# A decoder block on eight cores: each core's 64 tokens taken as four runs of 16, and attention cut to the keys a run can see

### Which function is being tuned?

```python
D_MODEL, SEQ, N_HEADS, HEAD_DIM = 1024, 512, 8, 64      # V_DIM = 128
PEER_HEADS, N_KEYS, PEER_TOPK = 8, 128, 16              # 16384 experts

xn = rms_norm(h, norm1_g)
b, c, u, q, k, v, g_conv, g_attn = split(xn @ w_in)
y_conv = (b * causal_dwconv3(c * u)) @ w_out_conv
# attention: two maps per head, every token looks at the keys up to its own position
s = einsum('bhmqd,bhmkd->bhmqk', rope(q), rope(k)) * HEAD_DIM ** -0.5
p = softmax(where(kpos <= qpos, s, NEG_INF))
o = einsum('bhqk,bhkd->bhqd', p[:, :, 0] - lam * p[:, :, 1], v)
y_attn = (rms_norm(o, subln_g) * (1 - lam_init)) @ w_out_attn
h = h + (sigmoid(g_conv) * y_conv + sigmoid(g_attn) * y_attn) @ w_o
# experts: 16 of 16384 for each token and head, rows of two tables gathered
xn = rms_norm(h, norm2_g)
experts, gates = top_k of the sums of (xn @ w_q) against keys1 and keys2
act = gelu(einsum('btd,bthkd->bthk', xn, u_tab[experts])) * gates
out = rms_norm(h + einsum('bthk,bthkd->btd', act, v_tab[experts]), final_norm_g)
```

### Which lines change?

A core now owns 16 tokens of each quarter of the sequence. A quarter's queries (8 heads x 16 tokens, one map) form a tile of 128 rows whose keys are the quarters up to its own: 128, 256, 384 and 512 wide. The tiles are taken narrowest first; each has buffers of its own instead of two and four shared ones. The score matmuls go from 16 of 64 rows and 64 stationary columns, 512 wide, to 32 of 128 rows and 32 stationary columns (zeros fill the rows of the other head), as wide as their quarter sees; transposes go from 16 to 10, and each matmul of `rows_under` covers the columns of the quarters that see the block of x. The token order interleaves, so the token copies on GpSimd are twice as many, the two tokens ahead of each run come by a transfer of their own with their own factors, and two masks are needed.

```diff
-EXT = OWN + HALO
+BLOCKS = 4
+RUN = OWN // BLOCKS
+BEFORE = BLOCKS * HALO
...
+WIDTHS = [(b + 1) * P for b in range(BLOCKS)]
...
-PAIRS = H // 2
+PAIRS = BLOCKS
...
+        def own_queries(hh):
+
+            rows = slice(hh * HD, (hh + 1) * HD)
+            return qT[rows].rearrange("p j h b t -> p (j h b) t")[:, :, hh * RUN:(hh + 1) * RUN]
+
+        def turned_queries(hh):
+
+            return bank[hh * HD:(hh + 1) * HD, 7].rearrange("p (n t) -> p n t", t=RUN)
+
+        def own_at(b):
+
+            return b % 2 * RUN
+
+        def pair_tile(n):
+
+            b = PAIR_ORDER[n // 2]
+            at = 2 * sum(WIDTHS[:b]) + n % 2 * WIDTHS[b]
+            return prob[:, at:at + WIDTHS[b]]
...
-                        sp.wait_ge(s_mm, KT // 2)
+                        sp.wait_ge(s_mm, KT)
...
+            sp.dma_start(xT_halo[:], x_halo).then_inc(halo_in, 16)
...
-                pool.tensor_copy(xT_own[:, c], xT_raw[:, c, 0:EXT]).then_inc(own_turned, 1)
-            pool.wait_ge(own_turned, DC)
-            pool.wait_ge(x_in[0], 16)
-            for n in range(SETS * QUARTERS):
-                k, g = n // QUARTERS, n % QUARTERS
-                if n:
-                    pool.wait_ge(own_copied, n)
-                pool.tensor_copy(h_sb[at_quarter(g), k], x_sb[k * TQ:(k + 1) * TQ, 0, g * QW:(g + 1) * QW])\
-                    .then_inc(own_copied, 1)
-            pool.wait_ge(own_copied, SETS * QUARTERS)
+                blocks = xT_raw[:, c].rearrange("p (a t) -> p a t", a=2)
+                runs = xT_own[:, c].rearrange("p (a e t) -> p a e t", a=2, e=2)
+                for e in range(2):
+                    at = e * P + own_at(e)
+                    pool.tensor_copy(runs[:, :, e], blocks[:, :, at:at + RUN]).then_inc(own_turned, 1)
+            pool.memset(qT[:], 0.0).then_inc(qT_zero, 1)
+            pool.wait_ge(own_turned, 2 * DC)
+            pool.wait_ge(qT_zero, 1)
+            for at, e in enumerate((1, 0)):
+                for n in range(SETS * QUARTERS):
+                    k, g = n // QUARTERS, n % QUARTERS
+                    if g == 0:
+                        pool.wait_ge(x_in[2 * k + e], 16)
+                    if at or n:
+                        pool.wait_ge(own_copied, at * SETS * QUARTERS + n)
+                    rows = own_at(e) + RUN
+                    pool.tensor_copy(h_sb[g * TQ:g * TQ + rows, k], x_sb[0:rows, 2 * k + e, g * QW:(g + 1) * QW])\
+                        .then_inc(own_copied, 1)
+            pool.wait_ge(own_copied, 2 * SETS * QUARTERS)
...
+            pool.wait_ge(mask_made, 2)
+            pool.wait_ge(k_ready, KT)
+            pool.memset(mask_odd[:, 0:T - P], 0.0).then_inc(mask_made, 1)
+            for to, at, n in ((RUN, 0, RUN), (0, RUN, RUN), (2 * RUN, 2 * RUN, P - 2 * RUN)):
+                pool.tensor_copy(mask_odd[:, T - P + to:T - P + to + n], mask_sb[:, T - P + at:T - P + at + n])\
+                    .then_inc(mask_made, 1)
...
-            copy(qT[:].rearrange("p h j t -> p j h t"),
-                 bank[:, 7].rearrange("p (j h t) -> p j h t", j=J, h=2)).then_inc(qT_ready, 1)
+            act.wait_ge(qT_zero, 1)
+            copy(own_queries(0), turned_queries(0)).then_inc(qT_ready, 1)
 
             def exp(t):
 
                 act.wait_ge(max_ready, t + 1)
-                if t >= 4:
-                    act.wait_ge(pT_mm, t // 2 - 1)
-                act.activation(prob[:, t % 4], ms[:, t % 2], ACT.Exp, scale=HD ** -0.5, bias=nmax[:, t:t + 1],
+                act.activation(pair_tile(t), pair_tile(t), ACT.Exp, scale=HD ** -0.5, bias=nmax[:, t:t + 1],
                                accum_out=zsum[:, t:t + 1]).then_inc(exp_done, 1)
 
-            def pT_split(p):
-
-                act.wait_ge(pT_mm, p + 1)
-                copy(pT_hi[:, :, p * P:(p + 1) * P], turned(6 + p % 2)).then_inc(pT_hi_done, 1)
+            def pT_split(n):
+
+                b = PAIR_ORDER[n]
+                act.wait_ge(pT_mm, n + 1)
+                copy(pT_hi[:, 0:b + 1, b * P:(b + 1) * P], turned(6 + n % 2)[:, 0:b + 1]).then_inc(pT_hi_done, 1)
...
-                copy(pxT[:, c], bank[:, c % 2], scale=g1[:, c:c + 1]).then_inc(px_ready, 1)
+                copy(pxT[:, c].rearrange("p (h b t) -> p b h t", h=H, b=BLOCKS),
+                     bank[:, c % 2].rearrange("p (b h t) -> p b h t", h=H, b=BLOCKS), scale=g1[:, c:c + 1]).then_inc(px_ready, 1)
...
+            dve.wait_ge(halo_in, 16)
+            own.after(v.tensor_tensor(xT_halo[:], xT_halo[:], g1.unsqueeze(2).to_broadcast([P, DC, BEFORE]), ALU.mult))
+            dve.wait_ge(rs_mm, 2)
+            v.tensor_tensor(xT_halo[:], xT_halo[:], bank[:, 6, 0:BEFORE].unsqueeze(1).to_broadcast([P, DC, BEFORE]), ALU.mult)\
                 .then_inc(own_ready, 1)
+            for e in range(2):
+                runs = xT_own[:].rearrange("p c (a e t) -> p c a e t", a=2, e=2)[:, :, :, e]
+                at = e * P + own_at(e)
+                rs_own = bank[:, 7].rearrange("p (a t) -> p a t", a=2)[:, :, at:at + RUN]
+                v.tensor_tensor(runs, runs, rs_own.unsqueeze(1).to_broadcast([P, DC, 2, RUN]), ALU.mult).then_inc(own_ready, 1)
...
-                dve.wait_ge(s_mm, t // 4 * 2 + t % 2 + 1)
-                if t >= 2:
-                    dve.wait_ge(exp_done, t - 1)
-                own.after(v.tensor_tensor_reduce(ms[:, t % 2], bank[:, SCORE_BANKS[t % 4]], mask_sb[:], 1.0, LOW, ALU.add,
-                                                 ALU.max, accum_out=smax[:, t:t + 1]))
+                b = PAIR_ORDER[t // 2]
+                mask = mask_odd if b % 2 else mask_sb[:]
+                dve.wait_ge(s_mm, t + 1)
+                own.after(v.tensor_tensor_reduce(pair_tile(t), bank[:, SCORE_BANKS[t % 4], 0:WIDTHS[b]], mask[:, T - WIDTHS[b]:T],
+                                                 1.0, LOW, ALU.add, ALU.max, accum_out=smax[:, t:t + 1]))
...
-                first, second = prob[:, t % 4], prob[:, t % 4 + 1]
+                first, second = pair_tile(t), pair_tile(t + 1)
...
-            def pT_rest(p):
-
-                cols = slice(p * P, (p + 1) * P)
-                dve.wait_ge(pT_hi_done, p + 1)
-                v.tensor_tensor(pT_lo[:, :, cols], turned(6 + p % 2), pT_hi[:, :, cols].bitcast(F32), ALU.subtract)\
-                    .then_inc(pT_lo_done, 1)
+            def pT_rest(n):
+
+                b = PAIR_ORDER[n]
+                cols = slice(b * P, (b + 1) * P)
+                dve.wait_ge(pT_hi_done, n + 1)
+                v.tensor_tensor(pT_lo[:, 0:b + 1, cols], turned(6 + n % 2)[:, 0:b + 1], pT_hi[:, 0:b + 1, cols].bitcast(F32),
+                                ALU.subtract).then_inc(pT_lo_done, 1)
...
+            dve.wait_ge(qT_mm, 1)
+            dve.wait_ge(qT_zero, 1)
+            v.tensor_copy(own_queries(1), turned_queries(1)).then_inc(qT_ready, 1)
...
+            row_max(0)
             for p in range(PAIRS):
-                row_max(2 * p)
                 row_max(2 * p + 1)
+                if p < PAIRS - 1:
+                    row_max(2 * p + 2)
                 difference(p)
...
+                pe.wait_ge(const_in, 16)
+                for b in range(TB):
+                    last = pe.matmul(bank[:, 6, 0:BEFORE], rs_1[:, b:b + 1].to_broadcast([P, P]), halo_pick[:, b],
+                                     start=b == 0, stop=b == TB - 1)
...
-            def head_rows(hh):
-                return slice(hh * HD, (hh + 1) * HD)
-
-            def scores(t):
-
-                if t == 0:
+            def scores(n):
+
+                if n == 0:
                     pe.wait_ge(k_ready, KT)
-                    pe.wait_ge(qT_ready, 1)
-                if t >= 4:
-                    pe.wait_ge(max_ready, t - 1)
-                for tile, at in ((t, (0, 1)), (t + 2, (1, 0))):
-                    for hh in range(2):
-                        last = pe.matmul(bank[head_rows(at[hh]), SCORE_BANKS[tile % 4]],
-                                         qT[head_rows(hh), tile // J, tile % J], kT[head_rows(hh), tile],
-                                         start=True, stop=True)
-                last.then_inc(s_mm, 1)
-
-            def turn_prob(p):
-                pe.wait_ge(diff_ready, p + 1)
-                if p >= 2:
-                    pe.wait_ge(pT_lo_done, p - 1)
-                turn(6 + p % 2, prob[:, 2 * p % 4 + 1]).then_inc(pT_mm, 1)
+                    pe.wait_ge(qT_ready, 2)
+                b = PAIR_ORDER[n]
+                for m in range(2):
+                    t = 2 * n + m
+                    if t >= 4:
+                        pe.wait_ge(max_ready, t - 3)
+                    for heads in range(H // 2):
+                        tile = 2 * heads + m
+                        last = pe.matmul(bank[at_quarter(heads), SCORE_BANKS[t % 4], 0:WIDTHS[b]],
+                                         qT[:, tile % J, tile // J, b], kT[:, tile, 0:WIDTHS[b]], start=True, stop=True)
+                    last.then_inc(s_mm, 1)
+
+            def turn_prob(n):
```

(127 more changed lines are left out.)

42 lines of the change are left out of this document (21 added, 21 removed).

### What does the profiler show before the change?

One profiled execution on the slowest core, in us unless ns is written; L12 is line 12 of the kernel. 1 busy time (PEld: TensorE's weight loads), 2 busy tenths in 40 slices (PEclk: granted clock), 3 DMA queues, 4 the chain that ended last, 5 costly groups with the idle time before them and its releaser, 6 DMA issues.

```text
span 400.3 us, 4876 instructions; the slowest of 8 cores (393.9 to 400.3 us)
## 1 busy us (share of the span) xinstructions
PE 266.7 (67%) x1890; PEld 136.8 (34%) x1890; DVE 198.8 (50%) x505; ACT 100.8 (25%) x192; POOL 94.3 (24%) x99
## 2 busy tenths in 40 slices
PE   7899999999998999895978532333611333213444
PEld 3688252645233777452334310111200111001211
DVE  2739924252276000525445199999843444533553
ACT  3786904242045611210121401111000000001212
POOL 3257000000000000001570327272834542330000
PEclk9988889999898999998596958555656565656555
DMA  7999995999999999996899999999999999999991
GB/s 221 315 342 334 332 350 179 295 328 322 320 323 339 336 341 341 342 341 225 277 317 341 345 336 345 331 340 344 333 325 333 341 333 347 341 339 338 341 314 77
DMA packets 19662, 126.73 MB, mean 317 GB/s; under 512 B 2452, under 2 KB 2836, under 8 KB 5304
## 3 DMA queue, kind: packets, MB, share of 16 engines
q0 software_dynamic: 9504, 67.11, 49.5%
q1 hardware_dynamic: 9416, 58.27, 43.4%
q10 hardware_dynamic: 720, 1.05, 1.0%
HBM read 126.17 MB, written 0.26 MB: 316 GB/s over the span
## 4 chain that ended last, share of the span: by engine, by line
PE 43%; DMA 24%; DVE 17%; issue 7%; ACT 5%; POOL 3%; POOLq 0%; ACTq 0%; DVEq 0%
DMA uv_first<-in_experts,expert 11%; DMA uv_first<-in_experts,last_rows 10%; PE bank L1170 9%; PE bank L1386 9%; DVE junk_d L1099 7%; PE bank L1191 5%; PE bank L1192 4%; PE bank L1193 4%; DMA ring<-in_k_first 2%; PE bank L1186 2%; PE bank L1361 2%; POOL uv L490 2%; DVE ms L880 1%; PE bank L1462 1%; PE bank L1221 1%
## 5 line engine op out<-in xcount | busy, mean ns | idle before, releaser
L490 POOL DMA_INDIRECT ring<-in_experts,expert x26 | 30.1, 1157 | 176.9 <-DVE expert L1055 149.3
L1386 PE MATMUL bank<-ring,spread 128*32 128x256 f32 x208 | 24.6, 628 | 44.7 <-DVE spread L1110 44.7
L1170 PE MATMUL bank<-ring,xT_own 128*64 128x512 f32 x192 | 47.9, 649 | 0.0
L1099 DVE CUSTOM_DVE_ANT_0 junk_d<-ring,xd 128x1024 bf16<-128x1024 f32 x26 | 31.8, 1224 | 23.9 <-DMA ring<-in_experts,expert 22.6
L749 ACT ACTIVATE hid<-dots,rs 128x4 f32<-128x4 f32 (+2 forms) x20 | 5.9, 296 | 129.0 <-DVE dots L1099 129.0
L1386 PE MATMUL bank<-home,spread 128*32 128x256 f32 x96 | 11.2, 628 | 27.9 <-DVE spread L1110 27.9
L1386 PEld LDWEIGHTS bank<-ring,spread 128*32 128x32 f32 x208 | 8.7, 166 | 58.6 <-DVE spread L1110 50.3
L563 ACT ACTIVATE k_rot<-bank 32x512 f32<-32x512 f32 x32 | 18.8, 589 | 20.3 <-PE bank L1193 16.1
L1170 PEld LDWEIGHTS bank<-ring,xT_own 128*64 128x64 f32 x192 | 13.8, 146 | 28.9 <-issue 28.9
L1099 DVE CUSTOM_DVE_ANT_0 junk_d<-home,xd 128x1024 bf16<-128x1024 f32 x12 | 14.7, 1224 | 15.1 <-DMA home<-in_experts,expert 14.8
L490 POOL DMA_INDIRECT home<-in_experts,expert x12 | 14.2, 1187 | 32.9 <-PE bank L1386 30.5
(11 more groups left out here) (247 smaller groups left out, 539.7 us busy)
## 6 DMA issues: line engine op xcount, KB each, us to landing
ring<-in_weights SPq DMA_DIRECT2D x40, 1024.0 KB, 14.6
late<-in_weights SPq DMA_DIRECT2D x4, 1024.0 KB, 26.9
home<-in_weights SPq DMA_DIRECT2D x4, 1024.0 KB, 17.4
x_sb<-in_x_tok SPq DMA_DIRECT2D x4, 512.0 KB, 17.0
uv_home<-in_weights SPq DMA_DIRECT2D x2, 1024.0 KB, 20.0
x_g<-in_x_rest SPq DMA_DIRECT2D x3, 512.0 KB, 9.6
ring<-in_k_first ACTq DMA_DIRECT2D x4, 256.0 KB, 10.5
ring<-in_k_next SPq DMA_DIRECT2D x2, 512.0 KB, 13.7
```

The lines of the kernel that those rows point to most:

```text
L490: pool.indirect_dma_start(out=dst, out_offset=None, in_=table, in_offset=bass.IndirectOffsetOnAxis(ap=rows, axis=0)).then_inc(landed, 16)
L1099: v.tensor_tensor_reduce(junk_d[:], uv_slot(s)[:, 0:D], xd[:, set_of(s)], 1.0, 0.0, ALU.mult, ALU.add, accum_out=dots[:, s:s + 1]).then_in ...
L1170: last = pe.matmul(bank[half * OWN:(half + 1) * OWN, b], lhs(2 * part + c), w[:, c, half], start=fresh and part == 0 and c == 0, stop=part ...
L1386: last = pe.matmul(bank[at_quarter(g), b, 0:QW], lhs, w[:, g * QW:(g + 1) * QW], start=start, stop=stop)
```

### What were the times without the change?

| | before |
|---|---|
| time, median of 3 runs | 403.39 us (403.0 to 410.25) |
| the profiled execution: time, span of its slowest core | 402.37 us, 400.3 us |
| spans of the eight cores | 393.9 to 400.3 us |
| busy PE, DVE, ACT, POOL | 266.7, 198.8, 100.8, 94.3 us |
| DMA moved, mean rate | 126.73 MB, 317 GB/s |
| chain that ended last: PE, DMA, DVE | 43%, 24%, 17% |

### What happened to the run time?

The kernel now needs 0.73% less time.

| | before | after |
|---|---|---|
| time, median (11 runs each, same chip) | 402.9 us | 399.86 us |
| ratio, 95% interval | | 0.9927 (0.9904 to 0.995) |
| the profiled execution: time, span of its slowest core | 402.37, 400.3 us | 399.75, 397.9 us |
| mean of the eight spans | 397.7 us | 394.0 us |
| first gather issued, mean of eight cores | 185.0 us | 181.5 us |

The changed kernel is 3.0 us faster, clear of noise and within 2%. Comparisons leave out executions in which one die ran at a lower clock and took some 6 to 20 us longer; where few are left, their number is given.

The account below looks back on a forecast made before the run. Transfers were taken to bound the kernel except for gaps. The list comes about 5 us sooner, the gap passes on about 4, less 1 for GpSimd: 3 us gained, so 400.4 us, range 395 to 405.

Parts of the forecast that it names:

- Transfer-bound but for the hole around the first lists: Transfers at 181 to 205 us: an earlier attention brings the first gathers into the gap, worth at most 5.6 us.
- four fifths: Gap around the first expert lists: of the 5 us by which the list comes sooner, it passes on about 4.
- The rows save 4 us, since a weight load of 0.19 us is a floor: Rows under the scores: each matmul's weight load limits savings to 0.35 us of 2.75 a chunk; 3 to 8 us, likeliest 4.
- 1.03 us counted by columns: Rows under the scores: saving per chunk if time follows the columns, cut to 5/8, instead of the weight-load floor.
- The softmax stage gives 1 us: Softmax on TensorE: transposes 1 us less, scores 1 us more, part of 1.2 us of VectorE waiting gone; about 1 us together.
- The list comes 5 us sooner: First expert list: savings in softmax and rows under the scores bring it about 5 us sooner.
- GpSimd's doubled copies and small instructions cost 1 us: Ahead of the rotary tables: token copies double from 5.0 us, with a few small instructions, costing 1 us on the path.
- The other side: GpSimd copies delay rotary tables, key banks and ring slots; transfers stall, 6 us lost against 4 won: 405.4 us; no separate chance.

### Why was the prediction right, and where its sum was not?

The time was forecast at 400.4 us and measured at 399.9, a gain of 3.0 us in both. The kind of gain was right; that its size agrees so closely is in part luck, as several terms of the sum were off and cancelled.

**The main cause of the gain.** Three chips ran the kernels; the first is that of the result. In the kernel before, on the first chip, TensorE reached the last of the four 1 MB weight pieces that the first expert queries need at about 177.9 us (mean of eight cores: the start of the matmuls on the third piece, and 0.5 us for those). No core waited for it. The changed kernel starts on it at 173.9 us, the moment it lands. From there to the first list of experts takes 7.6 us instead of 7.1, as three cores come out of the wait at half the clock, and the first gather comes 3.5 us sooner, 181.5 for 185.0 us. The transfers pause less around it: between 181 and 209.5 us the cores move 318 GB/s in the mean, 277 before, which at 340 GB/s is 3.4 us. The end follows: mean span 394.0 for 397.7 us. This chain is read from the two traces of that chip; no run took a part of the change back there. On the third chip, work taken off TensorE beyond that landing was worth nothing: the changed kernel took 401.6 us with full-width matmuls of the rows and 401.9 us with narrow ones.

**"Transfer-bound but for the hole around the first lists, which passes on what comes sooner, up to 5.6 us."** Right in kind. On the second chip the end follows the list until about 177 us and not below: with the first queries freed of their wait, lists at 172.2 us gave spans of 388.7 us, and lists at 176.6 us gave 388.6. Where the gain was measured the hole passed on nearly everything, not four fifths: 3.5 us of list gave 3.7 us of span.

**"The rows save 4 us, since a weight load of 0.19 us is a floor": a wrong reason, near the right amount.** Matmuls of 128 columns start 0.06 to 0.11 us apart, with two loads under way at once. A step of rows and values fell from 3.97 to 3.09 us: 0.88 us, near the 1.03 us counted by columns, so 7 us over eight steps. The Trainium skill, page "TensorE: Matmul & The Clock Gate", section "Step-by-step: what each phase is for", has the engine pull weight loads ahead of matmuls in flight; the overlapping loads in this trace agree. But of the 7 us only 3.8 arrived on the slowest core, 4.4 in the mean: from the first matmul of the rows to the values behind the last of them the stage took 26.2 us instead of 30.0 (in the mean 25.6 instead of 30.0). The first values now wait 2.1 us for ScalarE, 0.4 before, and after that wait five of the eight cores work at a lower clock for the next step (0.50 between 136 and 138 us on the slowest), which takes 4.6 us there instead of 3.09. The prediction had neither term.

**"The softmax stage gives 1 us": it gave 2.** From the first matmul of the scores to the first of the rows the slowest core took 19.2 us for 21.3, and the mean fell by 1.8 us. The parts forecast came: the scores took 4.9 us busy (3.9 before), the transposes 2.0 (2.8 before), and TensorE's 1.2 us of waiting went, all of it and not a part. Most of the rest goes with the clock: from 109 to 127 us it was 1.00 for 0.92. The rows stage began at 128.5 instead of 129.5 us.

**"The list comes 5 us sooner": TensorE does, the list does not.** The queries begin 5.05 us sooner on the slowest core and 6.4 us in the mean; the list comes 3.5 us sooner in the mean. The sum had no term for what the queries then need. The last of the four pieces lands when the saturated queue has come to it, whatever TensorE was spared ahead of it in these runs: at 170.0, 170.5 and 170.2 us on the second chip with full rows, with narrow rows and only one product of three in them, and with narrow rows and 24 matmuls fewer on the keys. Each had moved 56.1 or 56.2 MB by 170 us. This is the step that was missing. The wait and the clock behind it took 2.9 us, which was made up by what the sum had too small (1.4 us of TensorE's gain, four fifths for nearly all) and by a cost that hardly came (GpSimd's).

**"GpSimd's doubled copies and small instructions cost 1 us."** The copies took 7.3 us for 5.0, not the double, and the rotary tables were ready at 35.6 instead of 34.0 us; TensorE has no wait between 32 and 60 us (busy 28 of 28). It began the first projections 1.4 us later on the slowest core, 0.87 us of it in the eight instructions for the factors of the tokens ahead of each run; on the mean of the cores it was 0.2 us on the first chip and 1.0 us on the third.

**The other side.** The rotary tables came 1.5 us late, but the stall that should follow and 405.4 us did not: between 60 and 70 us the cores of that chip move 248 GB/s in the mean, 246 before. The change is nevertheless slower on the third chip, whose clock is not held down: 1.0045 of before (1.0019 to 1.0071). There TensorE has a granted clock of 1.00 between 32 and 60 us (0.86 on the slowest core of the first chip), arrives with its weights already before the change, and gains only waits, behind which its clock is 0.50. In one profile of each, the first gather came 3.6 us later: 1.5 us from a later landing, whose cause stays open, and 2.1 us from the clock. Over all executions the spans differ by 2.5 us, so this pair shows more than the typical loss.

### What carries over to other kernels?

Where transfers are saturated ahead of a stage, ask of every operand of the work behind it when it lands, not only when its user is ready: work taken away ahead counts up to that landing and not beyond. A TensorE that arrives early is not merely idle, it can come out of the wait at half its clock, so that less work ends later (with a third of the products of the rows left, the list came 2.3 us later than with full rows). And a gain that depends on how late one engine comes to another's result changes with the chip: time both on more than one before believing a per cent.

### What did the runs show of the hardware?

- The clock behind a wait. A TensorE that waited 0.2 to 2.1 us for the fourth piece, busy until then, mostly did the following 16 matmuls in 1.05 us and was at the list 6.98 us later; in the changed kernel on the third chip it waited at least twice, 1.4 to 3.3 us each, did them in 1.93 us at a granted clock of 0.50 (of 2.4 GHz, so 1.2) and needed 8.8 to 9.9 us. Single waits of about 2 us went either way: behind the same 2.1 us for ScalarE at the first values, three cores of the first chip kept a clock of 1.00, and five showed 0.51 to 0.71 between 135 and 137.5 us; for the fourth piece, waits of 2.1 and 2.3 us on two of its cores were followed by 1.95 us for the 16 matmuls, waits of 2.5 and 2.6 us on two others by 1.05.
- The clock under load differs by chip. Windows of the changed kernel, slowest core of the first chip, then core 2 of the third:

```profile
55.00:60.00 5.00, 5.00 (x25) 3.73 (x18) 0.00 (x0) 0.00 (x0) 0.00 (x0) 0.81 0.98 320
84.00:90.00 6.00, 6.00 (x26) 2.59 (x22) 2.75 (x5) 1.77 (x3) 0.00 (x0) 0.87 1.05 345
```

```profile
55.00:60.00 5.00, 5.00 (x28) 1.68 (x31) 2.03 (x4) 3.98 (x6) 0.00 (x0) 1.00 1.00 354
84.00:90.00 6.00, 6.00 (x31) 3.29 (x32) 1.69 (x3) 2.36 (x4) 0.00 (x0) 1.00 1.00 358
```

- The chips move the same bytes at different times: by 170 us 54.4 MB on the first, 55.3 on the third and 56.1 on the second (kernel before, kernel before, kernel with full rows).
